# Half-units of output and feed-forward weights ahead of time, and another order of the opening loads in a fused two-block kernel

**Profiler page.** The page is one execution under the profiler, slowest core; times in us unless marked ns, Lnnn a source line. Parts: engine busy times, 40 slices in busy tenths (PEclk is TensorE's granted clock), DMA queues, the critical chain, the costliest instruction groups (busy, mean ns, idle before and its releaser), DMA issues.

```text
span 2008.0 us, 24889 instructions
## 1 busy us (share of the span) xinstructions
PE 1935.3 (96%) x9258; PEld 1609.1 (80%) x9258; DVE 1312.6 (65%) x2067; ACT 946.8 (47%) x1448; POOL 128.8 (6%) x95
## 2 busy tenths in 40 slices
PE   7799899778999999999999999989999999999999
PEld 3378788557888888888888889889998888888887
DVE  4888888979699755555555556577667554555554
ACT  2455566534554344344434455456455444444442
POOL 0000000010001200200110021010000010100000
PEclk9999999889999999999999999999999999999999
DMA  8998686878889765555555546544545466666654
GB/s 333 390 398 322 230 276 213 284 271 312 288 310 329 273 198 181 196 190 189 189 190 188 189 141 212 188 131 150 176 141 177 147 210 189 193 192 188 194 177 178
DMA packets 128970, 447.79 MB, mean 223 GB/s; under 512 B 14289, under 2 KB 14673, under 8 KB 128465
## 3 DMA queue, kind: packets, MB, share of 16 engines
q1 hardware_dynamic: 124928, 433.74, 63.6%
q0 software_dynamic: 1712, 7.87, 1.1%
q10 hardware_dynamic: 2210, 4.61, 0.6%
HBM read 441.96 MB, written 4.19 MB: 222 GB/s over the span
## 4 chain that ended last, share of the span: by engine, by line
PE 89%; DMA 4%; DVE 4%; issue 1%; ACT 1%; POOL 0%; SPq 0%; ACTq 0%; DVEq 0%; POOLq 0%
PE g L1563 27%; PE g L1564 27%; PE g L1568 27%; DMA raw<-in_w_ada 2%; PE pT L1587 1%; PE pS L1587 1%; DVE raw L1923 1%; PE pO L1639 1%; PE g L1579 1%; PE pS L1657 0%; PE pT L1600 0%; ACT whi L1700 0%; DMA raw<-in_w_in 0%; PE pO L1587 0%; PE pS L1607 0%
## 5 line engine op out<-in xcount | busy, mean ns | idle before, releaser
L1918 DVE TENSOR_TENSOR wlo<-raw,whi 128x1024 fp32r<-128x1024 f32 (+4 forms) x554 | 657.0, 1193 | 503.8 <-ACT whi L1700 473.5
L1700 ACT ACTIVATE whi<-raw 128x1024 fp32r<-128x1024 f32 (+4 forms) x554 | 554.8, 1006 | 620.7 <-PE g L1568 568.2
L1563 PE MATMUL g<-whi,lhsA_hi 128*128 128x512 f32 (+4 forms) x1840 | 698.4, 381 | 28.1 <-issue 11.2
L1564 PE MATMUL g<-whi,lhsA_lo 128*128 128x512 f32 (+4 forms) x1840 | 686.4, 375 | 0.0
L1568 PE MATMUL g<-wlo,lhsA_hi 128*128 128x512 f32 (+4 forms) x1840 | 463.4, 374 | 3.1 <-DVE wlo L1918 3.1
L1563 PEld LDWEIGHTS g<-whi,lhsA_hi 128*128 128x128 f32 x1840 | 348.6, 189 | 85.7 <-issue 24.3
L1564 PEld LDWEIGHTS g<-whi,lhsA_lo 128*128 128x128 f32 x1840 | 349.1, 190 | 51.4
L1568 PEld LDWEIGHTS g<-wlo,lhsA_hi 128*128 128x128 f32 x1840 | 338.2, 189 | 58.0 <-DVE wlo L1918 3.6
L1563 PE MATMUL g<-whi,lhsF_hi 128*128 128x512 f32 x512 | 201.6, 394 | 0.0
L1564 PE MATMUL g<-whi,lhsF_lo 128*128 128x512 f32 x512 | 199.4, 389 | 0.0
L1918 DVE TENSOR_TENSOR wlo<-region,whi 128x1024 fp32r<-128x1024 f32 (+1 forms) x98 | 125.4, 1283 | 80.9 <-ACT whi L1700 77.2
(11 more groups left out here) (271 smaller groups left out, 1529.2 us busy)
## 6 DMA issues: line engine op xcount, KB each, us to landing
raw<-in_w_ff SPq DMA_DIRECT2D x183, 512.0 KB, 4.2
raw<-in_w_in SPq DMA_DIRECT2D x162, 512.0 KB, 4.1
raw<-in_w_ada SPq DMA_DIRECT2D x137, 512.0 KB, 5.3
region<-in_w_ff SPq DMA_DIRECT2D x73, 512.0 KB, 4.2
raw<-in_w_in SPq DMA_DIRECT2D x80, 384.0 KB, 3.2
raw<-in_w_out SPq DMA_DIRECT2D x59, 512.0 KB, 5.3
region<-in_w_ada SPq DMA_DIRECT2D x38, 512.0 KB, 6.0
raw_wide<-in_w_ada SPq DMA_DIRECT2D x17, 512.0 KB, 8.7
```

Source lines behind the costliest of these rows:

```text
L1563: eng.matmul(o, p.xh[:, kk, t * P:t * P + P], h, start=p.first and kk == 0, stop=False)
L1564: eng.matmul(o, p.xl[:, kk, t * P:t * P + P], h, start=False, stop=False)
L1700: eng.activation(p.hi, p.raw, ACT.Copy).then_inc(p.hi_done[0], 1)
L1918: eng.tensor_tensor(p.lo, p.raw, p.hi.bitcast(F32), ALU.subtract).then_inc(p.lo_done[0], 1)
```

**Old kernel.**

| what | before |
|---|---|
| time, median of 3 (lowest, highest) | 2011.68 us (2010.24, 2012.58) |
| profiled execution: time / span | 2009.78 us / 2008.0 us |
| PE busy | 1935.3 us, 96% of the span |
| PEld busy | 1609.1 us, 80% |
| DVE busy | 1312.6 us, 65% |
| ACT busy | 946.8 us, 47% |
| POOL busy | 128.8 us, 6% |
| mean granted TensorE clock | 0.987 of full |
| loaded from HBM | 441.96 MB |

**Reference program.**

```python
def first_block(x, c, ...):
    mod = silu(c) @ w_ada + b_ada                      # w_ada: 2048 x 12288
    shift_m, scale_m, gate_m, shift_f, scale_f, gate_f = jnp.split(mod, 6, axis=-1)
    h = modulate(rmsnorm(x, g_norm_mix), shift_m, scale_m)
    dq, dk, dv, q_lat, kv_lat, k_pe = jnp.split(h @ w_in, IN_SPLITS, axis=-1)
    ...                                                # 8 differential heads, 8 latent heads
    mix = jnp.concatenate([o_diff, o_mla], axis=-1) @ w_out          # 2048 x 2048
    x = x + gate_m * mix
    h = modulate(rmsnorm(x, g_norm_ffn), shift_f, scale_f)
    f = jnp.square(jax.nn.relu(h @ w_ff1)) @ w_ff2                   # 2048 x 8192 x 2048
    x = x + gate_f * f
    return rmsnorm(x, g_final)

# second block, first part
mkv = rms_norm(mem, mem_norm_gain) @ w_mem_kv          # 256 x 2048 @ 2048 x 1024
```

**Patch.** Two units of `w_out` (columns 1024 to 2047) have their first halves run during the tail of the heads (`u_kept`), are kept in row buffers, and are added to the residual later (`add_kept`), so that units 2 and 3 of the output projection have four pairs each left. Six feed-forward units instead of four run their first half before any second half. In the opening, ada tiles are put in by `fill` only after the first pair of the input projection (`early`), memory weights are fetched one tile ahead instead of three, and the first input unit fetches and splits one tile before its first modulation blocks and the others after. The scheduler gets a wait ahead of the norm root, other `AHEAD` values, other hold points for ada tiles, and the load of `gfin` one group later, since its place now holds two of the kept feed-forward sums.

```diff
-AHEAD, SLACK = (3.0, 3.5, 2.0, 2.0), 0.0
+AHEAD, SLACK = (5, 3.5, 3.5, 2), 0.0
...
+    fpart += [region[:, c:c + 1024].rearrange("p (t d) -> p t d", t=2) for c in (6144, 7168)]
...
     def fill():
-        while adas:
+        while adas and not state["early"]:
             i = state["slot"] % state["ring"]
-            if raw_free[i] is None or (state["hold"] and adas[0][0] >= 20):
+            if raw_free[i] is None or (state["hold"] and adas[0][0] >= state["hold"]):
                 break
...
-            ahead = j + (3 if plan[j][2] else 4)
+            ahead = j + (1 if plan[j][2] else u.get("ahead", 4))
...
-            consume_to(ahead)
+            late = u.get("ahead") and i == 0
+            consume_to(j + 1 if late else ahead)
             k = u["pairs"][i] + u["k_off"] // 2
             while lhs.ready[k] is None:
                 pump(1, 3, True)
                 for c in wanted.pop(k, ()):
                     ada_token(c)
+            if late:
+                consume_to(ahead)
...
+    u_kept = units([("w_out", 512 * i, 512, (0, 8), lhsA) for i in (2, 3)])
...
-    u_out += units([("w_out", 512 * i, 512, 16, lhsA) for i in range(2, 4)])
+    u_out += units([("w_out", 512 * i, 512, (8, 8) if i in (2, 3) else 16, lhsA) for i in range(2, 4)])
...
-    u_fh = units([("w_ff1", 512 * i, 512, (0, 8), lhsA) for i in range(4)])
+    u_fh = units([("w_ff1", 512 * i, 512, (0, 8), lhsA) for i in range(6)])
     for g in range(4):
-        u_f1 += units([("w_ff1", 512 * (4 * g + i), 512, 16 if g else (8, 8), lhsA) for i in range(4)])
+        u_f1 += units([("w_ff1", 512 * (4 * g + i), 512, 16 if 4 * g + i >= 6 else (8, 8), lhsA) for i in range(4)])
...
         q_.release(k)
+        yield "dve", [k]
         t_of[name] = mark("rms")
...
+    u_h0[0]["ahead"] = 2
...
     for i in range(6):
-        par, tok = run(u_h0[i], width=3)
+        if i == 0:
+            run(u_h0[0], width=3, hi_i=1)
+            state["early"] = False
+        par, tok = run(u_h0[i], width=3, lo_i=int(i == 0))
...
+    kept = {}
+    for i, u in zip((2, 3), u_kept):
+        par, tok = run(u, steps=1, width=6)
+        r = take(rows)
+        kept[i] = r, evac(par, tok, 512, r.ap, ONE, *r.after)
     for u in u_out[0:2]:
-        run(u, steps=2, width=4, hi_i=4)
-    first_out = run(u_out[0], steps=2, width=6, lo_i=4)
+        run(u, steps=1, width=6, hi_i=4)
+    first_out = run(u_out[0], steps=1, width=6, lo_i=4)
...
+    def add_kept(j):
+        (r, tok), toks = kept[j], []
+        g_t = gate(0, j)
+        for t in range(2):
+            tm = pick(tmps)
+            k, ka = mark("gated"), mark("added_p")
+            step("gate_rows", tm.ap, r.ap[:, t, :], j, tok, tm.after, g_t, k)
+            step("add_rows", t, j, tm.ap, k, x_tok[j], "pool", ka)
...
     for j in range(4):
         if j == 3:
             ff_at = state["limit"] = u_fh[0]["tiles"][0]
-            run(u_out[3], hi_i=3)
+            run(u_out[3], hi_i=1)
             stats_now()
-            run(u_out[3], lo_i=3, hi_i=6)
-            state["hold"] = True
+            run(u_out[3], lo_i=1, hi_i=2)
+            state["hold"] = 20
...
-            got = run(u_out[3], lo_i=6)
+            run(u_out[3], lo_i=2, hi_i=3)
+            state["hold"] = 1
+            got = run(u_out[3], lo_i=3)
...
+        if j + 2 in kept:
+            add_kept(j + 2)
...
     step("norm_diag", [t_of["ssr", j] for j in range(4)], stage, t_rr)
+    state["hold"] = 20
...
         if g == 1:
             bg.append(mem_keys(keys, t_keys))
-            step("load_gfin", stage)
+        if g == 2:
+            step("load_gfin", fence())
...
-        for i in range(4 if g == 0 else 0):
+        for i in range(6 if g == 0 else 0):
...
-            if g == 0:
+            if ("fpart", 4 * g + i) in t_of:
                 ks = mark("summed")
-                step("sum_parts", G[2 * par:2 * par + 2], fpart[i], r.ap, tok, t_of["fpart", i], r.after, ks)
+                step("sum_parts", G[2 * par:2 * par + 2], fpart[4 * g + i], r.ap, tok, t_of["fpart", 4 * g + i], r.after, ks)
```

More of the change, by code:

```diff
@@ L381, in build @@
     raw_free = [[] for _ in raw_sem]
-    state = dict(slot=0, ring=NRAW + 4, split=0, nsplit=0, unit=0, hold=False, limit=None, defer=None, turn=0)
+    state = dict(slot=0, ring=NRAW + 4, split=0, nsplit=0, unit=0, hold=0, early=True, limit=None, defer=None, turn=0)
     pairs, used_up, fetched = {}, {}, {}
@@ L1142, in add_in @@
         x_tok[j] = toks
+    def add_kept(j):
[6 more added lines that the diff above has]
+            step("add_rows", t, j, tm.ap, k, x_tok[j], "pool", ka)
+            tm.release(ka)
+            toks.append(ka)
+        r.release(k)
+        x_tok[j] = toks
     slots[NRAW:] = [region[:, 8192 + 1024 * i:9216 + 1024 * i] for i in range(2)]
@@ L1215, in build @@
             bg.append(mem_keys(keys, t_keys))
-            step("load_gfin", stage)
+        if g == 2:
+            step("load_gfin", fence())
         lhs_f.ready = [None] * 8
-        for i in range(4 if g == 0 else 0):
+        for i in range(6 if g == 0 else 0):
             par, tok = run(u_fh[i], width=3)
             t_of["fpart", i] = evac(par, tok, 512, fpart[i], ONE, *stage)
-        state["hold"] = False
+        state["hold"] = 0
         for i in range(4):
@@ L1231, in build @@
             gfree[par] = [ks]
-            bg.append(relu2(r, ks, i, g == 0))
+            bg.append(relu2(r, ks, i, ("fpart", 4 * g + i) in t_of))
         if g == 3:
```

**Predicted.** PE was taken to bound the kernel; 12 (tail pauses) + 2 (clock) + 5 (opening) = 19 us off 2011.7, less 2 us for extra DVE and ACT work, gave 1995 us, between 1982 and 2010.

**Outcome.** The edit saved 0.76% of the run time.

| | before | after |
|---|---|---|
| time, median | 2011.57 us (2010.24 to 2014.19, 6 runs) | 1997.09 us (1993.15 to 1998.54, 6 runs) |
| ratio, 95% interval | | 0.9924 (0.9912 to 0.9937) |
| profiled execution: time / span | 2009.78 / 2008.0 us | 1998.54 / 1996.4 us |
| PE busy | 1935.3 us | 1932.7 us |

The change takes 14.5 us off, by the medians. The profiled pair differs by 11.2 us, and its spans by 11.6 us, since the profiled execution after is the slowest of its six and the one before, at 2009.78 us, is faster than all six of the table; what follows accounts for the 11.6 us between the two spans.

A forecast was written before the change was run, and what follows sets the result against it.

The forecast's parts named there:

- The kept output halves: Heads' tail, 350 to 450 us: eight kept output pairs fill PE's waits, 12 us, and the clock rises, about 2 us.
- 12 us of pauses filled: Heads' tail, 350 to 450 us: eight kept pairs take 21 us against 22.9 us idle; 12 us counted as filled.
- a clock that falls less: Between 350 and 450 us: with fewer pauses the granted clock of 0.90 should rise, worth about 2 us.
- Less 2 us for extra DVE and ACT work: Whole kernel: 2 us taken off the summed gain for extra work on DVE and ACT.
- The six feed-forward halves fill no idle that I see: Feed-forward: six first halves gain nothing; the root's wait between 450 and 500 us, 6.6 us idle, stays.
- The opening: Before the first input pair: one split instead of four saves about 4 us, memory weights perhaps 2 us; 5 us counted.
- what is put off must come later: Opening: DMA is at 0.99 there, so postponed work returns later; hence only 5 us counted.
- The way to the other side: Held-back ada tiles pile up on DVE, 350 to 500 us; heads end 20 us later, about 2017 us; slower: chance 0.12.

**Why the prediction came out right, and which of its steps did not.**

**The main cause.** The time was forecast at 1995 us and came to 1997.09 us. The kernel is faster because eight pairs of the output projection now fill TensorE's pauses in the heads' tail, and because the rest of the change makes up for most of what these pairs cost later, when TensorE waits for the last modulation blocks. With the kept output halves alone the kernel took 2019.62 us, 9.5 us more than before, with one wait of 18.1 us for a modulation block. With the change's opening, look-ahead and hold points as well it took 2005.43 us, and that wait was 11.4 us. With two more feed-forward half-units, which is the whole change, it took 1997.09 us, 14.5 us less than before, and the wait is 4.2 us. With all of the change but the kept halves it took 2009.19 us, 0.9 us less than before, which isn't clear of noise.

**The kept output halves: right in mechanism, sized 14 us for the tail, measured 19.8 us there.** The prediction counted 12 us of pauses filled and 2 us for a clock that falls less. By the two traces the stretch from the heads' scores near 325 us to the end of the last output pair is shorter by 19.8 us: 163.4 us before (326.92 to 490.35), 143.6 us after (324.77 to 468.41), with 649 matmuls in each. PE's waits in it fell from 23.0 to 9.4 us, so 13.6 us are pauses. The other 6.2 us are the same matmuls taking less time: the mean granted clock was 0.90 and 0.90 in the two windows from 350 to 450 us before and is 0.93 and 0.97 after. That the clock makes all of the 6.2 us is argued, not isolated.

**"Less 2 us for extra DVE and ACT work": sized too small, and a wait in its place.** What the traces show there is an order, and not more work: PE waits 10.8 us for the norm root instead of 6.6, because ada tiles stand in DVE's order ahead of the last gated rows, which begin 4.2 us after PE's last output pair. They stood there before too and were done in time.

**"The six feed-forward halves fill no idle that I see": the step that failed.** It looked for pauses in the trace of before, and there were none at that place. But the kernel reaches the norm root 17.8 us earlier (479.18 us instead of 496.97), while the stream of ada tiles, from which the last modulation blocks are made, falls behind: the last block's low part was written at 553.3 us before and at 564.3 us after. The pause is made by the gain itself. With four halves instead of six and all else changed, the kernel took 2005.43 us, 8.3 us more, and TensorE waited 11.4 us for those blocks; with six it waits 4.2 us. That the wait is for the ada tiles is shown by leaving 16 of them out (half the sum of the last four columns): the kernel with the kept halves alone fell from 2019.62 to 1996.79 us and its 18.1 us wait was gone, and the kernel before with the same tiles left out stayed at 2011.26 us against 2010.92. The prediction also gave no term to the new look-ahead and hold points of the ada tiles. Beside the kept halves they and the opening are worth 14.2 us (2019.62 to 2005.43), and with them the last block comes at 552.3 us instead of 564.4; which of them does it wasn't isolated.

**The opening: sized 5 us, measured 2.5 us.** With the opening alone the kernel took 2007.57 us against 2010.09. The first input pair starts 7.2 us earlier, but by the latent heads' scores, at 257 us, 2.5 us are left. In the changed kernel three waits stand on the way, 1.5 and 0.8 us for splits and 2.2 us for a modulation block, where the kernel before has one of 1.4 us, as the prediction's "what is put off must come later" had it.

**The way to the other side was nearly named.** The prediction had ada tiles pile up between 350 and 500 us and make the heads end 20 us late, at 2017 us. The kept halves alone did take 2019.62 us, through the ada tiles, but the heads ended early; it was the block behind them that was late.

The sum of the two traces, in us: opening −2.2, pauses of the tail −13.6, faster matmuls there −6.2, root's wait +4.2, waits for feed-forward modulation blocks +4.9; together −12.9, against −11.6 between the spans. The remaining 1.3 us were not placed. These are dates of one execution each: the kernel with the kept halves alone, which has the old opening, reached the heads' scores 0.9 us ahead of the kernel before, so the opening's term is known to about a microsecond.

That the forecast came so near is in part luck. The tail gave 5.8 us more than the 14 us counted for it; the opening gave 2.8 us less than its 5 us, and the two waits behind the tail took 9.1 us (4.2 and 4.9) where 2 us were allowed. Errors of both signs partly cancelled.

The Trainium skill, "Perfetto Trace Analysis", section "Optimization Strategy", says that where a kernel's most-contended engine changes over time, interleaving these regimes may improve performance. This case agrees in part: moving output pairs into the tail took 13.6 us of pauses away, and yet that move alone made the kernel 9.5 us slower.

**What to carry to other kernels.**

When work is moved forward to fill a pause, list everything that the next stage needs and date each item in the trace of before: what used to arrive with slack becomes the new wait, and that trace shows no pause for it. Look for a second piece of ready work to put there, or bring the late stream forward too. A part of a change that fills nothing in the old trace can still be what lets the other part pay, so try parts alone and left out: here −0.9 and +9.5 us made −14.5 us together.

**What was unexpected of the hardware.**

DVE's low splits take twice as long while GpSimd adds rows. In the changed kernel, DVE's timeline around one such split, and GpSimd's over the same time:

```profile
442.86 2.30 DVE L1953 TENSOR_TENSOR wlo<-region,whi 128x1024 fp32r<-128x1024 f32 x1
445.09 2.30 DVE L1953 TENSOR_TENSOR wlo<-raw,whi 128x1024 fp32r<-128x1024 f32 x1
```

```profile
442.42 3.89 POOL L2344 TENSOR_TENSOR region<-region,tmp 128x512 f32<-128x512 f32 x2 [0.63 <-DVE tmp L2166]
```

Each takes 2.30 us, where the same split with GpSimd idle, at 423.83 us, took 1.22 us. The kept halves bring four more of these adds (40 instead of 36) into the tail, where DVE is busy 43 to 47 of each 50 us. The Trainium skill, "SBUF — State Buffer", section "Who interferes with whom", says that a VectorE instruction with two SBUF inputs contends with a GpSimd instruction that reads SBUF. The trace agrees that such a pair overlaps badly (2.30 us against 1.22). What the adds cost the whole kernel was not measured by itself.
